# Gathering expert tokens with rounded fp32 halves in place of fp32 matmuls

## The edit

The turned tokens are no longer kept as one fp32 tile but as a high and a low fp32r tile, and `Pm` becomes fp32r. A gather is then 32 fp32r matmuls of 128 columns (high, then low, for each of 16) in place of 16 fp32 matmuls. ACT's four copies write the high tile; four new subtractions on DVE write the low one, two before the logits are read and two right before the first selection. One large subtraction, `up_a_low(1, 1)`, moves from before the logits to behind the first selection. To make room, three activation buffers of the expert stage are placed over constants (`seq`, `cos`, `sin`) that are not used any more by then; five columns of padding align them.

```diff
-                  ("chan_sin", P), ("pair", 2), ("below", P), ("iota", P), ("iota8", 8), ("seq", 2 * 512),
+                  ("chan_sin", P), ("pair", 2), ("below", P), ("iota", P), ("iota8", 8), ("gap", 5), ("seq", 2 * 512),
...
-        Pm = at("Pm", [2, (E + 1) * SLOTS])
-        htok = at("htok", [2, D])
+        Pm = at("Pm", [2, (E + 1) * SLOTS], dt=F32R)
+        tokh = at("tokens_high", [2, D], dt=F32R)
+        tokl = at("tokens_low", [2, D], dt=F32R)
         hgh = at("gathered_high", [KD, SLOTS], dt=F32R)
         hgl = at("gathered_low", [KD, SLOTS], dt=F32R)
-        msil = at("msil", [2, 2 * P])
-        mprod = at("mprod", [2, 2 * P])
-        mah = at("mact_high", [2, 2 * P], dt=F32R)
+        tail = const_at + CONST["seq"][0]
+        msil = at("msil", [2, 2 * P], tail)
+        mprod = at("mprod", [2, 2 * P], tail + 4 * P)
+        mah = at("mact_high", [2, 2 * P], tail + 8 * P, dt=F32R)
...
                         for t in range(2):
-                            last = mm(banks[6 + hf][:, kk * P:(kk + 1) * P], htok[:, t, k * P:(k + 1) * P],
-                                      Pm[:, t, bass.ds(col, SLOTS)], start=t == 0, stop=t == 1)
+                            mm(banks[6 + hf][:, kk * P:(kk + 1) * P], tokh[:, t, k * P:(k + 1) * P],
+                               Pm[:, t, bass.ds(col, SLOTS)], start=t == 0, stop=False)
+                            last = mm(banks[6 + hf][:, kk * P:(kk + 1) * P], tokl[:, t, k * P:(k + 1) * P],
+                                      Pm[:, t, bass.ds(col, SLOTS)], start=False, stop=t == 1)
...
-                fn(htok[:, t, hf * 512:(hf + 1) * 512], banks[1 + r][:, :], ACT.Copy).then_inc(S("htok_ready"), 1)
+                fn(tokh[:, t, hf * 512:(hf + 1) * 512], banks[1 + r][:, :], ACT.Copy).then_inc(S("tokens_high_ready"), 1)
...
+            def tokens_low(hf):
+
+                for t in range(2):
+                    dve.wait_ge(S("tokens_high_ready"), 2 * hf + t + 1)
+                    a = slice(hf * 512, (hf + 1) * 512)
+                    tt(tokl[:, t, a], banks[1 + 2 * hf + t][:, :], tokh[:, t, a].bitcast(F32), ALU.subtract) \
+                        .then_inc(S("tokens_low_ready"), 1)
+
             up_b_low(0, 0)
-            up_a_low(1, 1)
+            tokens_low(0)
             dve.wait_ge(S("logits_full"), 1)
...
-            step(dve.memset(Pm[:, :, E * SLOTS:(E + 1) * SLOTS], 0.0))
+            tokens_low(1)
+            step(dve.memset(Pm[:, :, E * SLOTS:(E + 1) * SLOTS].bitcast(F32), 0.0))
...
                 if n == 0:
+                    up_a_low(1, 1)
                     weights()
```

More of the change, by code:

```diff
@@ L155, in build @@
         xT = at("xT", [KD, T])
+        const_at = top[0]
         const = at("const", [CONST_LEN])
@@ L764, in experts @@
                 if n == 0:
-                    pe.wait_ge(S("htok_ready"), 4)
+                    pe.wait_ge(S("tokens_low_ready"), 4)
                 gather(0)
@@ L1611, in select_rest @@
                         comb = R[:, COMB, t].unsqueeze(2).broadcast_to([P, E, SLOTS])
-                        last = tt(Pw[:, t], Pm[:, t, 0:E * SLOTS].rearrange("p (e s) -> p e s", s=SLOTS), comb, ALU.mult)
+                        last = tt(Pw[:, t], Pm[:, t, 0:E * SLOTS].bitcast(F32).rearrange("p (e s) -> p e s", s=SLOTS), comb, ALU.mult)
                     last.then_inc(S("weighted_ready"), 1)
```

## What the kernel has to compute

```python
def moe_swiglu(h, router, w1, w3, w2):
    logits = (h @ router).astype(jnp.float32)
    top_v, top_i = lax.top_k(logits, TOP_K)             # TOP_K = 2
    wts = jax.nn.softmax(top_v, axis=-1)
    comb = jnp.sum(jax.nn.one_hot(top_i, N_EXPERTS) * wts[..., None], axis=-2)
    return sum(comb[..., e:e + 1] * swiglu(h, w1[e], w3[e], w2[e]) for e in range(N_EXPERTS))

def swiglu(h, w1, w3, w2):                              # 1024 -> 3584 -> 1024
    return (jax.nn.silu(h @ w1) * (h @ w3)) @ w2
```

## The kernel as it stood

| what | value |
|---|---|
| time, median of 3 | 2276.48 us (2275.37 to 2276.8) |
| profiled execution | 2275.89 us, span 2274.1 us |
| PE busy | 2168.6 us, 95% of the span |
| DVE busy | 1714.3 us, 75% |
| ACT busy | 1121.4 us, 49% |
| chain of waits, share of PE | 89% |
| expert stage, from 1250 us to the end | 1024 us, PE busy 1010.46 us, DMA share 0.88 at 336 GB/s |

### Profiler output for the unedited kernel

The page is one execution under the profiler, slowest core; times in us unless marked ns, Lnnn a source line. Parts: engine busy times, 40 slices in busy tenths (PEclk is TensorE's granted clock), DMA queues, the critical chain, the costliest instruction groups (busy, mean ns, idle before and its releaser), DMA issues.

```text
span 2274.1 us, 27842 instructions
## 1 busy us (share of the span) xinstructions
PE 2168.6 (95%) x9866; PEld 1716.3 (75%) x9866; DVE 1714.3 (75%) x2158; ACT 1121.4 (49%) x1276; POOL 42.7 (2%) x84
## 2 busy tenths in 40 slices
PE   7989999998899999789998999999999999999998
PEld 6764776654777777575997888888888888888886
DVE  6776587645667666675844798889898888988895
ACT  3315221203333332434333776777777777767774
POOL 0000000000000000000000000000000000000000
PEclk8998999999999999898998999999999999999999
DMA  7500143342443443140545698989899998989893
GB/s 311 185 33 1 70 157 138 132 146 109 177 152 145 164 148 108 76 144 18 182 171 191 251 398 329 374 330 373 345 353 350 351 374 326 365 333 373 329 373 125
DMA packets 77284, 512.38 MB, mean 225 GB/s; under 512 B 8738, under 2 KB 9890, under 8 KB 22820
## 3 DMA queue, kind: packets, MB, share of 16 engines
q1 hardware_dynamic: 65700, 469.59, 54.7%
q0 software_dynamic: 11520, 41.95, 5.2%
HBM read 510.46 MB, written 1.05 MB: 225 GB/s over the span
## 4 chain that ended last, share of the span: by engine, by line
PE 89%; DVE 7%; issue 2%; ACT 2%; DMA 1%; SPq 0%; DVEq 0%; ACTq 0%
PE bank L804 9%; PE bank L802 9%; PE bank L803 9%; PE bank L553 5%; PE bank L555 5%; PE bank L554 5%; PE bank L665 5%; PE bank L823 4%; PE bank L825 4%; PE bank L824 4%; PE bank L675 4%; PE bank L509 2%; PE bank L721 2%; PE bank L706 2%; PE bank L696 2%
## 5 line engine op out<-in xcount | busy, mean ns | idle before, releaser
L931 ACT ACTIVATE down_high<-W 128x1024 fp32r<-128x1024 f32 x224 | 237.1, 1064 | 139.2 <-PE bank L825 139.1
L1261 DVE TENSOR_TENSOR up_b_low<-W,up_b_high 128x2048 fp32r<-128x2048 f32 x112 | 256.6, 2291 | 56.4 <-ACT up_b_high L924 56.4
L1268 DVE TENSOR_TENSOR down_low<-W,down_high 128x1024 fp32r<-128x1024 f32 x224 | 271.9, 1224 | 31.9 <-ACT down_high L931 22.0
L553 PE MATMUL bank<-h_high,tile_high 128*128 128x512 f32 (+1 forms) x704 | 259.1, 368 | 11.7 <-DVE tile_low L1308 11.7
L1255 DVE TENSOR_TENSOR up_a_low<-W,up_a_high 128x2048 fp32r<-128x2048 f32 x112 | 255.8, 2284 | 1.9 <-ACT up_a_high L918 1.9
L555 PE MATMUL bank<-h_high,tile_low 128*128 128x512 f32 (+1 forms) x704 | 238.9, 339 | 0.0
L554 PE MATMUL bank<-h_low,tile_high 128*128 128x512 f32 (+1 forms) x704 | 238.8, 339 | 0.0
L918 ACT ACTIVATE up_a_high<-W 128x2048 fp32r<-128x2048 f32 x112 | 213.0, 1902 | 2.1 <-PE bank L804 2.1
L924 ACT ACTIVATE up_b_high<-W 128x2048 fp32r<-128x2048 f32 x112 | 213.1, 1903 | 0.0
L823 PE MATMUL bank<-down_high,mact_high 128*128 128x512 f32 x448 | 186.4, 416 | 2.6 <-DVE down_low L1268 2.6
L825 PE MATMUL bank<-down_low,mact_high 128*128 128x512 f32 x448 | 176.2, 393 | 0.0
(11 more groups left out here) (224 smaller groups left out, 4131.1 us busy)
## 6 DMA issues: line engine op xcount, KB each, us to landing
W<-in_moe_up SPq DMA_DIRECT2D x224, 1024.0 KB, 5.4
W<-in_moe_down SPq DMA_DIRECT2D x112, 1024.0 KB, 4.8
W<-in_w_mod_later POOLq DMA_DIRECT2D x80, 512.0 KB, 3.7
W<-in_ffn SPq DMA_DIRECT2D x33, 1024.0 KB, 4.8
W<-in_attn_blocks SPq DMA_DIRECT2D x24, 1280.0 KB, 6.0
W<-in_attn_blocks SPq DMA_DIRECT2D x22, 1024.0 KB, 5.4
W<-in_attn_blocks SPq DMA_DIRECT2D x8, 1536.0 KB, 6.7
shift_tiles<-in_w_mod_first SPq DMA_DIRECT2D x8, 512.0 KB, 14.4
```

The costliest lines, as they stand in the source:

```text
L553: mm(b[:, 0:n], wh[:, r, k, :], hh[:, k, 0:n], start=k == 0, stop=False)
L1261: tt(bl[u][:], raw_b[u].rearrange("p (k n) -> p k n", k=KD // 2), bh[u][:].bitcast(F32), ALU.subtract) \
L1268: tt(cl[:, h, :], raw_c[u][:, h * D:(h + 1) * D], ch[:, h, :].bitcast(F32), ALU.subtract) \
```

## Forecast, written ahead of the run

TensorE was taken as the bound in the expert stage, with gather cost between experts on the path. The terms -10.6 - 1.9 + 1.4 = -11.1 us gave 2265.4 us; predicted 2265.5 us, range 2260 to 2313 us.

## Measured

The kernel needs nearly the same time, 0.19% more.

The changed kernel takes 2279.73 us (median of 20 runs, 2278.64 to 2282.08) against 2275.69 us before: ratio 1.0019, interval 1.0012 to 1.0025, that is 4.0 us slower. The profiled execution took 2279.88 us, its span is 2278.0 us against 2274.1.

A forecast was written before the change was run, and what follows sets the result against it.

The forecast's parts named there:

- a rival that did not come: All gathers: 128-column fp32r matmuls cost 0.223 us each, adding 3.57 us to each of eight; 2313 us; slower overall 0.32.
- The price of a matmul: Later gathers in the expert stage: 0.07 us per fp32r matmul, 2.24 us a gather, 1.33 us less, eight times 10.6 us.
- The reason for 0.07 us: Gather matmuls: two 128-column turns with own weight loads pass in 0.14 us, so the weight load allows 0.07 us.
- The first gather: Gather ahead of the experts, slower before at 6.29 us: estimated to save 1.9 us.
- Two of the new subtractions: DVE's chain right before the selection: 0.70 us each, delaying the first gather by 1.4 us.
- The milder one: Gathers: a weight load that needs the 0.11 us of now gives 2277 us; no chance of its own stated.
- The rest of the change: Other two subtractions fall into DVE's wait for the logits, the moved large one into the gather; no cost counted.

## Afterwards

### Why the prediction was wrong

The forecast was 2265.5 us, faster; measured are 2279.73 us, 4.0 us slower. The expected gain stayed away because an fp32r matmul of 128 columns costs 0.11 us, what a pass of the fp32 gather cost, and not 0.07 us. The main cause of the loss is the form of the first gather: its fp32r matmuls do not bring TensorE's clock back, where the fp32 passes did. With nothing but the gather's form changed the kernel took 2278.02 us against 2275.00 us (ratio 1.0013, 1.0004 to 1.0022); with all of the change but the gather in fp32 it took 2276.31 us (ratio 1.0001, 0.9992 to 1.0010). The measured time lies inside the stated range, 2260 to 2313 us, by luck: the upper end stood for a rival that did not come, and no part of the prediction had the clock in it.

- **The price of a matmul: an fp32r matmul of 128 columns was to cost 0.07 us, so that each later gather saves 1.33 us.** This step failed, and with it the expected gain of 10.6 us. The matmul costs 0.11 us, and a later gather 3.52 us in place of 3.57: 0.4 us for all eight. Two cycles for each of 128 columns fitted the fp32 pass, but for fp32r 0.11 us is a floor: with each gather matmul split into two of 64 columns, each half cost 0.111 us again. The kernel before held a warning, in the timeline of PE at the rank products, which stand ahead of the first gather: fp32 matmuls of 8 columns, two passes each, step by 0.43 us at half clock, 0.21 us a pass, as much as an fp32r matmul of 128 columns took in the first gather at that clock.

```profile
1246.43 0.57 PE L746 MATMUL bank<-R,const 128*128 128x8 f32 x2
1246.86 0.57 PE L747 MATMUL bank<-R,const 128*128 128x8 f32 x2
```

- **The reason for 0.07 us: two turns (transpositions on TensorE, of 128 columns and with their own weight loads) pass in 0.14 us, so the weight load lets this through.** This inference misled. A turn is another operation: its weight-load record lasts 139 ns (min, median and max follow the count), the fp32 gather's 192 ns.

```profile
L811 PEld LDWEIGHTS bank<-const,mprod x224: 138/139/144, 1268.6 to 2252.5; 128*128 128x128 f32 x112
```

```profile
L757 PEld LDWEIGHTS bank<-Pm,htok x288: 187/192/333, 1250.1 to 2249.3; 128*128 128x128 f32 x144
```

  The Trainium skill, "TensorE: Matmul & The Clock Gate", section "Weight-path perf modes — Fast Weight Load (FWL) and DoubleRow", says that the fast weight load is not on for fp32 inputs. No run here shows whether it was on for the fp32r gather. The section "Terms" of the same page of the Trainium skill says that the transpose mode is 4 times faster for fp32. The trace agrees in direction: 0.07 us for a turn, 0.11 us for a gather matmul. That the weight load is what sets the floor fits these records but is not shown; no run took it away by itself.

- **The first gather was to save 1.9 us.** It lost 0.8 us (7.13 us in place of 6.32), and the first up products of the experts behind it 2.5 us more. The prediction noted that the first gather ran slowly, but not that TensorE was at half clock there (granted clock 0.50), nor that the gather was the work in which full clock came back, 5.1 us after its start. With fp32r it came back 14.2 us after its start, so the whole gather stepped by 0.21 us and the first 13 up matmuls by 0.43 in place of 0.23 us.

- **Two of the new subtractions, right ahead of the selection, were to cost 1.4 us.** They cost 1.2 us on the path. What that did to the time hung on the gather's form. From the first router matmul to DVE's first product of the experts the kernel before took 32.89 us. The two subtractions alone, added to it, made that 0.6 us longer only: the fp32 gather started 1.2 us later, but had full clock 3.9 us after its start in place of 5.1 us. The fp32r gather alone made it 2.4 us longer, both together 4.5 us: with the delay, the clock returned 34.1 us after its fall in place of 30.7 us.

- **The rivals.** That an fp32r matmul of 128 columns costs as much as a whole fp32 matmul of two passes, 2313 us, did not come. The milder one, that it needs the 0.11 us of now, was right for the later gathers (its reason, the weight load, is not shown); its 2277 us left the clock out.

- **The rest of the change was to cost nothing.** Nothing shows for the large subtraction moved behind the selection and the buffers over the constants: they were there in the run with the fp32 gather, together with the delay, at ratio 1.0001 (0.9992 to 1.0010).

### What to carry to other kernels

Before counting on a cheaper number format for short matmuls, look in the trace for a matmul of the same form with fewer columns: where 8 columns cost what 128 do, as here, the columns are not the price. Where TensorE has just come out of waits, read the granted clock in fine windows and ask which work brings it back: here an exchange of matmuls of equal length moved that point by 7 to 10 us, and the main stage paid for it in its first matmuls.

### What the runs showed of the hardware

TensorE being busy without a break was not enough for full clock. At half clock (1.2 GHz, granted clock 0.50) the fp32 gather had it back 3.9 to 5.1 us after its start, in three kernels; the fp32r gather, as many passes of the same 128 columns at the same 0.21 us, ran 7.1 us at half clock to its end, in three kernels. Begun at full clock, the fp32r gather fell to half after 1.5 us, when 1.7 us of idle time stood ahead of it. Split into 64-column matmuls it fell from full to half clock 3.2 us after its start in the middle of the expert stage, with no idle time ahead, and the kernel took 2356.35 us. The eight later gathers of 128 columns, 3.5 us each, kept full clock (granted clock 1.00 from 1265.3 to 2270 us). What the chip counts for this, no run here shows.
